# Second tile's attention taken behind the first tile's dot products, with the diagonal products on GpSimd and two groups of stores on SyncE

**Trace summary.** How to read it: one execution, slowest core, us unless ns; L and a number is a source line. 1 busy time by engine, 2 the same in 40 slices (tenths; PEclk the granted TensorE clock), 3 DMA queues, 4 the chain that set the end, 5 groups by cost and what they waited for, 6 DMA issues and landing times.

```text
span 2625.9 us, 31456 instructions
## 1 busy us (share of the span) xinstructions
PE 1837.9 (70%) x11629; PEld 1208.7 (46%) x11629; DVE 1092.6 (42%) x1948; ACT 417.1 (16%) x944; POOL 705.5 (27%) x600
## 2 busy tenths in 40 slices
PE   5899999988889953676739898674343306565574
PEld 2577777868868952565735565221111202211120
DVE  2200002515674497766670007316877870000014
ACT  0100000122272221435310110201100100000021
POOL 1000000000010024434363223345643662232234
PEclk9999999999999975877869999767656556777686
DMA  9999997444037689999999999999999999999998
GB/s 384 346 327 326 347 326 235 128 110 147 11 110 238 204 285 415 413 412 412 413 419 413 419 415 418 411 406 382 394 393 391 404 390 388 341 422 421 421 419 361
DMA packets 285414, 894.06 MB, mean 340 GB/s; under 512 B 26407, under 2 KB 160603, under 8 KB 212115
## 3 DMA queue, kind: packets, MB, share of 16 engines
q0 software_dynamic: 78384, 569.78, 53.5%
q1 hardware_dynamic: 178962, 296.36, 32.1%
q10 hardware_dynamic: 27916, 25.95, 3.0%
HBM read 883.35 MB, written 17.21 MB: 343 GB/s over the span
## 4 chain that ended last, share of the span: by engine, by line
DMA 40%; PE 34%; DVE 11%; POOL 6%; issue 4%; SPq 3%; ACT 1%; DVEq 0%; POOLq 0%; PEldq 0%; ACTq 0%
DMA sb_ring<-in_peer_u_dram,sb_dist 18%; DMA sb_ring<-in_peer_v_dram,sb_modT 18%; PE ps L426 14%; POOL sb_ring L2741 6%; DVE sb_ring L2186 4%; PE ps L2657 4%; PE ps L213 3%; PE ps L1938 2%; SPq L1429 2%; DMA sb_ring<-in_w_ada_dram 2%; SPq L1428 1%; PE ps L2369 1%; PE ps L777 1%; PE ps L787 1%; PE ps L2406 1%
## 5 line engine op out<-in xcount | busy, mean ns | idle before, releaser
L2186 DVE SCALAR_TENSOR_TENSOR sb_ring<-sb_ring,sb_pT 128x2048 f32<-128x2048 f32 x264 | 603.1, 2292 | 233.5 <-DMA sb_ring<-in_peer_u_dram,sb_dist 189.7
L2741 POOL DMA_INDIRECT sb_ring<-in_peer_u_dram,sb_dist x256 | 393.2, 1536 | 540.5 <-DVE sb_ring L2186 369.8
L2657 PE MATMUL ps<-sb_ring,sb_xT 128*32 128x512 f32 x2048 | 337.2, 757 | 183.5 <-DMA sb_ring<-in_peer_v_dram,sb_modT 181.2
L2741 POOL DMA_INDIRECT sb_ring<-in_peer_v_dram,sb_modT x256 | 253.0, 988 | 553.7 <-PE ps L2657 528.2
L426 PE MATMUL ps<-sb_hT,sb_ring 128*128 128x264 f32 x1600 | 360.3, 387 | 0.0
L426 PEld LDWEIGHTS ps<-sb_hT,sb_ring 128*128 128x128 f32 x1600 | 302.7, 190 | 63.6 <-issue 12.6
L2657 PEld LDWEIGHTS ps<-sb_ring,sb_xT 128*32 128x32 f32 x2048 | 51.1, 121 | 406.8 <-DMA sb_ring<-in_peer_v_dram,sb_modT 351.2
L2485 PE MATMUL ps<-sb_ident,sb_ring 128*128 128x128 f32 x512 | 105.7, 365 | 135.7 <-DMA sb_ring<-in_cache_cmp_kv_dram 110.3
L2485 PEld LDWEIGHTS ps<-sb_ident,sb_ring 128*128 128x128 f32 x512 | 79.6, 187 | 159.6 <-DMA sb_ring<-in_cache_cmp_kv_dram 128.7
L1735 PE MATMUL ps<-sb_work,sb_pT 128*64 128x512 f32 (+1 forms) x96 | 68.2, 803 | 109.2 <-ACT sb_work L1613 107.2
L2539 ACT ACTIVATE sb_pT<-ps 128x256 f32<-128x256 f32 x256 | 127.4, 659 | 99.9 <-PE ps L2485 99.7
(11 more groups left out here) (613 smaller groups left out, 2390.2 us busy)
## 6 DMA issues: line engine op xcount, KB each, us to landing
sb_ring<-in_w_ada_dram SPq DMA_DIRECT2D x48, 2048.0 KB, 10.3
sb_ring<-in_w_in_dram SPq DMA_DIRECT2D x26, 2048.0 KB, 14.3
sb_ring<-in_peer_wq_dram SPq DMA_DIRECT2D x18, 1024.0 KB, 14.6
sb_ring<-in_cache_cmp_kv_dram SPq DMA_DIRECT2D x68, 256.0 KB, 12.5
sb_ring<-in_w_out_dram SPq DMA_DIRECT2D x8, 2048.0 KB, 8.8
sb_ring<-in_cache_cmp_kv_dram ACTq DMA_DIRECT2D x60, 256.0 KB, 10.6
sb_ring<-in_w_out_dram SPq DMA_DIRECT2D x14, 1024.0 KB, 9.5
sb_pT<-in_peer_wq_dram SPq DMA_DIRECT2D x14, 1024.0 KB, 17.0
```

What stands on the lines that cost most here:

```text
L2186: dve.scalar_tensor_tensor(R3(rows), R3(rows), 1.0, h2r[t] if t < NT else R3(h2w), ALU.mult, ALU.mult, accum_out=(dots if t < NT else dots ...
L2657: mm = pe.matmul(bank(G % 2)[32 * q:32 * q + 32, :], w, rows[:, 512 * q:512 * q + 512], start=j == 0, stop=j == last)
L2741: pool.indirect_dma_start(rbuf[e % NBUF], None, io["peer_u" if kind == "u" else "peer_v"][0], bass.IndirectOffsetOnAxis(index, 0)).then_in ...
```

**Starting point.**

| what | value |
|---|---|
| median of three runs | 2629.49 us (2623.81 to 2630.97) |
| profiled execution, span | 2625.9 us |
| busy: PE, DVE, ACT, POOL | 1837.9, 1092.6, 417.1, 705.5 us |
| chain that ended last: DMA, PE, DVE, POOL | 40%, 34%, 11%, 6% |
| DMA over the whole span | 340 GB/s |
| `w_out` block of 2048 KB, issue to landing | 8.8 us (median of 8) |

**Task.**

```python
x = x + g1[:, None] * (mixed @ w_out)
h = rmsnorm(x, norm_ffn) * (1.0 + sc2[:, None]) + sh2[:, None]
...
q = (hb @ w_q).astype(f32).reshape(PEER_BLOCK, PEER_HEADS, 2, PEER_QDIM // 2)
...
best_s, best_j = lax.top_k(cand, PEER_TOPK)
eid = jnp.take_along_axis(cid, best_j, axis=-1)
gate = jax.nn.softmax(best_s, axis=-1)
act = jax.nn.gelu(jnp.einsum('nd,nhkd->nhk', hb.astype(f32), u_tab[eid].astype(f32)))
out = jnp.einsum('nhk,nhkd->nd', gate * act, v_tab[eid].astype(f32))
```

**Patch.**

- The attention turns of tile 1 leave their place. VectorE's part stands among the first 20 dot products of tile 0 (two dots to a turn), TensorE's and ScalarE's part ahead of the compression of the cache pages.
- What tile 1's attention still needs is kept: value rows and distances are copied or made by GpSimd in free columns of `pT`, and the query weights' third place moves to other columns, loaded in two halves.
- GpSimd makes the eight diagonal value products `vdiag` of the samples; SyncE issues the six key and value stores, ahead of the third `w_out` block.
- The gate of the delta output is one instruction for tile 0 and one for the rest, instead of one per head.
- All but the first part of the compression weights, and what follows them in SyncE's order, wait for the last attention output; the load places of the first two parts are swapped.

```diff
@@ -974,10 +974,10 @@
...
-        def dve_vdiag(dve, a):
+        def pool_vdiag(pool, a):
...
-                dve.wait_ge(sem("outer"), 2 * (a - 1))
-            dve.tensor_tensor(vdiag[a % 2], vrow.unsqueeze(1).to_broadcast([P, 4, P]), B2(fold[:, 4 * a:4 * a + 4], P), ALU.mult
+                pool.wait_ge(sem("outer"), 2 * (a - 1))
+            pool.tensor_tensor(vdiag[a % 2], vrow.unsqueeze(1).to_broadcast([P, 4, P]), B2(fold[:, 4 * a:4 * a + 4], P), ALU.mult
...
@@ -995,10 +995,9 @@
...
-        def dve_o_gate(dve, h):
-            dve.wait_ge(sem("o_normed"), HEADS)
-            dve.wait_ge(sem("z_ready"), 1)
-            dve.scalar_tensor_tensor(mix3[:, 8 + h, :], mix3[:, 8 + h, :], gnT, pT3[:, B_Z + h, :], ALU.mult, ALU.mult).then_inc(sem("delta_mixed"), 1)
+        def dve_o_gate(dve, lo, hi):
+            dve.scalar_tensor_tensor(mix3[:, 8:16, lo:hi], mix3[:, 8:16, lo:hi], gnT, pT3[:, B_Z:NBLK, lo:hi], ALU.mult, ALU.mult
+                                     ).then_inc(sem("delta_mixed"), 1)
...
@@ -1103,10 +1102,16 @@
...
-        score = [work[:, 4608:5128], work[:, 5128:5648], levels[:, 0:520]]
+        scores_at = [[work[:, 4608:5128], work[:, 5128:5648], levels[:, 0:520]],
+                     [work[:, 4608:5128], work[:, 5128:5648], work[:, 2048:2568]]]
+        score_of = lambda i: scores_at[i // HEADS][i % 3]
+        kept_rows = pT[:, 2112:3136].rearrange("p (t c d) -> p t c d", t=NT, d=HD)
+        dist_kept = pT[:, 3696:3952]
...
-        dist3, cdist3, cseen3 = v3(dist, 0, NT, T), v3(cdist, 0, NT, NCP), v3(cseen, 0, NT, NCP)
+        dist_of = [dist[:, 0:T], dist_kept]
+        cdist3, cseen3 = v3(cdist, 0, NT, NCP), v3(cseen, 0, NT, NCP)
+        value_rows = lambda t, kt, br, kh: kvr[:, kt, (6 if br == 0 else 10) + kh, :] if t == 0 else kept_rows[:, kt, 2 * br + kh, :]
...
@@ -1134,13 +1142,24 @@
...
+            pool.wait_ge(sem("step_rows_moved"), 1)
+            for a in range(8):
+                pool_vdiag(pool, a)
...
+            pool.wait_ge(sem("cmpk_ready"), 3)
+            for kt in range(NT):
+                for br in range(2):
+                    pool.tensor_copy(kept_rows[:, kt, 2 * br:2 * br + 2, :], kvr[:, kt, 6 + 4 * br:8 + 4 * br, :]).then_inc(sem("rows_kept"), 1)
+            pool_distances(pool, sem("dist_kept"), 1)
+        out_sems.update(win_copied=16 * NB, kv_out=96)
+
+        def sp_kv(sp):
+            sp.wait_ge(sem("kv_rows"), 9)
...
-                pool.dma_start(outs[name + "_p"][0, 0].rearrange("(t p) s h d -> p t (s h d)", p=P),
+                sp.dma_start(outs[name + "_p"][0, 0].rearrange("(t p) s h d -> p t (s h d)", p=P),
...
-                pool.dma_start(to.rearrange("b s h d -> b (s h d)"), kvs.rearrange("p c d -> p (c d)")[:, 512 * i:512 * i + 512]).then_inc(sem("kv_out"), 16)
-        out_sems.update(win_copied=16 * NB, kv_out=96)
+                sp.dma_start(to.rearrange("b s h d -> b (s h d)"), kvs.rearrange("p c d -> p (c d)")[:, 512 * i:512 * i + 512]).then_inc(sem("kv_out"), 16)
...
@@ -1197,51 +1216,66 @@
...
+            for i in range(HEADS):
+                if i + 2 < HEADS:
+                    pe_att_scores(pe, i + 2)
+                pe_att_turn(pe, i)
...
+        def pe_late_att(pe):
+            pe.wait_ge(sem("keyscores"), HEADS)
+            pe.wait_ge(sem("rows_out"), 8)
+            pe.wait_ge(sem("rows_kept"), 4)
+            pe_att_scores(pe, HEADS)
+            pe_att_scores(pe, HEADS + 1)
+            pe_ids(pe, 0)
+            pe.wait_ge(sem("ids_ready"), 1)
+            for i in range(HEADS, N_ATT):
+                if i + 2 < N_ATT:
+                    pe_att_scores(pe, i + 2)
+                pe_att_turn(pe, i)
+                if i > HEADS:
+                    pe_att_out(pe, i - 1)
+            pe_att_out(pe, N_ATT - 1)
@@ -1272,99 +1306,110 @@
...
+        def act_late_att(act):
+            act_att_exps(act, HEADS)
+            act_att_exps(act, HEADS + 1)
+            for i in range(HEADS, N_ATT):
+                act_att_turned(act, i)
+                if i + 2 < N_ATT:
+                    act_att_exps(act, i + 2)
+
...
+            for i in range(HEADS):
+                dve_att_scale(dve, i)
+                if i + 1 < 8:
+                    dve_added(dve, i + 1)
+                if i + 2 < HEADS:
+                    dve_att_tops(dve, i + 2)
+                if i == 4:
+                    dve.wait_ge(sem("o_normed"), HEADS)
+                    dve.wait_ge(sem("z_ready"), 1)
+                    dve_o_gate(dve, 0, P)
...
@@ -1400,9 +1445,10 @@
...
-        wq_tile = [ring[:, 2, :], ring[:, 3, :], pT[:, 0:SLOT]]
+        ring_wq = lambda j: ring[:, j, :].rearrange("p (k c n) -> p k c n", k=KD, c=2)
+        wq_tile = [ring_wq(2), ring_wq(3), pT3[:, 20:52, P:T].rearrange("p (k c) n -> p k c n", c=2)]
...
-        wq_full = lambda h: (items_before(2) + 32, items_before(3) + 32, 0)[h % 3] + 16 * (h // 3 + 1)
+        wq_full = lambda h: (items_before(2) + 32, items_before(3) + 32, 0)[h % 3] + (32 if h % 3 == 2 else 16) * (h // 3 + 1)
...
@@ -1486,7 +1533,8 @@
...
-            dve.wait_ge(sem("o_mm_att"), N_ATT)
+            dve_o_gate(dve, P, TC)
+            dve.wait_ge(sem("rows_kept"), 4)
...
@@ -1900,6 +1949,8 @@
...
+                    if m == 2:
+                        sp_kv(sp)
...
@@ -1928,8 +1984,8 @@
...
-            pe.wait_ge(sem("o_moved"), N_ATT)
-            pe.wait_ge(sem("delta_mixed"), HEADS)
+            pe.wait_ge(sem("o_moved"), HEADS)
+            pe.wait_ge(sem("delta_mixed"), 1)
...
@@ -2286,11 +2343,23 @@
...
+            dve_att_tops(dve, HEADS)
+            dve_att_tops(dve, HEADS + 1)
...
-            dve_dots(dve, 0, 4, SLOTS)
+            for i in range(HEADS, N_ATT):
+                n = 4 + 2 * (i - HEADS)
+                dve_att_scale(dve, i)
+                if i + 2 < N_ATT:
+                    dve_att_tops(dve, i + 2)
+                dve_dots(dve, 0, n, n + 1)
+                if i > HEADS:
+                    dve_att_move(dve, i - 1)
+                dve_dots(dve, 0, n + 1, n + 2)
+            dve_att_move(dve, N_ATT - 1)
+            dve_dots(dve, 0, 20, SLOTS)
...
@@ -2355,6 +2424,8 @@
...
+            pe.wait_ge(sem("o_moved"), N_ATT)
+            pe.wait_ge(sem("delta_mixed"), 2)
...
@@ -2463,6 +2534,8 @@
...
+                if n_ == 1:
+                    sp.wait_ge(sem("o_mm_att"), N_ATT)
...
@@ -2475,6 +2548,9 @@
...
+            pe.wait_ge(sem("score_read"), N_ATT)
+            pe.wait_ge(sem("pt_moved"), N_ATT)
+
...
@@ -2672,7 +2749,7 @@
...
-            pe_ids(pe, 0)
+            pe_late_att(pe)
...
```

More of the change, by code:

```diff
@@ L937, in old @@
             return r
-        w2b, hpart, hidp, ckTp, cvp, cmpk = old(256), old(256), old(32), old(16), old(256), old(2 * CMP * 17)
+        w2b, hpart, hidp, ckTp, cvp, cmpk = old(256), old(256), old(32), pT[:, 4752:4768], pT[:, 4768:5024], old(2 * CMP * 17)
         egb, krows, vrow = old(64), [old(P), old(P)], old(P)
@@ L1116, in full_at, with pool_distances @@
             eng.wait_ge(full[G % RING], full_base[G % RING] + 16 * (G // RING + 1))
+        def pool_distances(pool, c, t):
+            step(pool, c, pool.iota(dist_of[t], [[-1, T]], base=t * P, channel_multiplier=1, allow_small_or_imprecise_dtypes=True))
+            step(pool, c, pool.affine_select(out=dist_of[t], in_=dist_of[t], compare_op=ALU.is_ge, fill=FAR, base=t * P,
+                                             pattern=[[-1, T]], channel_multiplier=1))
         def pool_att_consts(pool):
             c = sem("att_consts")
+            pool_distances(pool, c, 0)
             for t in range(NT):
-                step(pool, c, pool.iota(dist3[:, t, :], [[-1, T]], base=t * P, channel_multiplier=1, allow_small_or_imprecise_dtypes=True))
-                step(pool, c, pool.affine_select(out=dist3[:, t, :], in_=dist3[:, t, :], compare_op=ALU.is_ge, fill=FAR, base=t * P,
-                                                 pattern=[[-1, T]], channel_multiplier=1))
                 step(pool, c, pool.iota(cdist3[:, t, :], [[-CMP, NCP]], base=t * P - (CMP - 1), channel_multiplier=1,
@@ L1198, in pe_kv @@
             pe.wait_ge(sem("q_scaled_att"), 1)
[L1200 to L1225, removed]
+            pe_att_scores(pe, 0)
+            pe_att_scores(pe, 1)
             pe_o_spread(pe, range(4, HEADS))
@@ L1228, in pe_kv @@
             pe.wait_ge(sem("o_normed"), HEADS)
[L1229 to L1234, removed]
-                if i >= 1:
[L1236 to L1241, removed]
+            for i in range(HEADS):
+                if i + 2 < HEADS:
+                    pe_att_scores(pe, i + 2)
+                pe_att_turn(pe, i)
+                if i >= 1:
+                    pe_att_out(pe, i - 1)
@@ L1242, in pe_kv, with pe_att_scores @@
                 if i + 2 < 8:
                     pe_outer(pe, i + 2)
-            outputs(N_ATT - 1)
+            pe_att_out(pe, HEADS - 1)
+        def pe_att_scores(pe, i):
+            t, h = divmod(i, HEADS)
```

(146 more changed lines are left out.)

**Estimate beforehand.** Bounds: VectorE's attention turns until 817 us, then TensorE's w_out product and queries, then full DMA queues from 970.77 us. 31 - 23 - 5 gave about 3 to 4 us gained: 2625 us, range 2602 to 2646 us.

**Effect.** The edit cost 2.8% of the run time.

The changed kernel took 2701.1 us (median of 4 runs, 2699.89 to 2705.5), the kernel before 2626.65 us beside it (2623.25 to 2630.97): 1.0284 times the time, 95% interval 1.0265 to 1.0304. It is slower by 74 us. The profiled execution after has a span of 2699.4 us against 2625.9 us.

A forecast was written before the change was run, and what follows sets the result against it.

The forecast's parts named there:

- a gain likelier than a loss: Whole kernel: faster by over 0.3% 0.40, within 0.3% 0.34, slower by over 0.3% 0.26.
- the dots could begin about 31 us earlier: Front of tile one's dot products: some 35 us freed, less 4 us, so the dots start about 31 us earlier.
- 782 us was expected: End of tile one's attention: last output at about 782 us without second-tile turns and five diagonal products, freeing some 35 us.
- 4 us were taken for the third block: Third w_out block: waits for stored states, which take 14.6 us to land and leave only about 4 us earlier.
- VectorE's turns among the dots: First 20 dots: turns become about 8 us, 79 us in all, gathering about 21 MB; 30 MB moved before.
- 9 MB at 413 GB/s: DMA during the first 79 us of dots: the missing 9 MB of traffic cost 23 us.
- the weights no longer loaded ahead: Compression weights held until the late attention is over: about 2 MB of w1 cost 5 us.
- the strongest way to the other side: Compressed pages start so late they end after the dots and the next stage waits: about 2645 us.

**Why the prediction was wrong.**

The main cause: the change lets the load of 48 of the samples' 64 compression weight blocks (3.1 MB) start only behind the late attention, at 1024 us, when the gathers for the dot products fill the DMA queues. There the two queues got turns packet for packet: between 1060 and 1155 us 4991 gather packets of 7.3 KB on average passed and 4749 packets of 0.65 KB. The cache pages behind this load came 134 us after its release, TensorE's compression of the pages ended at about 1457 us, 102 us after the last dot, and the next stage, the `peer_v` rows, waited for it. Put into the kernel before by itself, the late load cost 70 us; the whole change cost 74 us. With the same number of bytes read from the same moment in long pieces (rows of `w_out` in place of the weights) the kernel took 2644.7 us instead of 2701.1 us, and with the gathers held back until the weights had landed it took 2647.4 us.

Beside these counts the Trainium skill, "DMA: Bandwidth & Descriptors", section "Queues, rings and completion order", says that each DMA engine goes round its queues a packet at a time. The trace agrees on the turns: between 1080 and 1100 us 1076 gather packets passed and 1075 of SyncE's. The page has a typical packet hold 9 to 17 descriptors. Here, with the packet records from 1080 to 1140 us counted in steps of 0.3 us, the two queues never differ by more than 4 over all 16 DMA engines, so single pieces of 512 B went one for one with gathered rows of 8 KB, and the measurement decides.

Step by step:

- The prediction was 2625 us in a range of 2602 to 2646 us, with a gain likelier than a loss. The time was 2701.1 us, 55 us above it.
- It said that the dots could begin about 31 us earlier, counted to where the two opening maxima of the late attention start. Measured: 948.05 us against 970.77 us, 22.7 us; in the profiles of the other kernels with the moved attention it was 16.0 to 23.3 us. The first `w_out` product began at 784.07 us, where 782 us was expected. Then 4 us were taken for the third block, whose load waits for the stored states, on the ground that the store can leave about 4 us earlier. It left 2.5 us earlier and was done at 796.8 us, the load took 9.59 us, and TensorE idled 5.13 us for it. The first two pairs of blocks were also slower, 17.04 and 16.13 us against 14.56 and 14.29 us, at a mean granted clock of 0.84 and 0.90 of 2.4 GHz where it was 1.00 before. The prediction had no term for that.
- It said that VectorE's turns among the dots would hold 20 dots to 79 us, with 21 MB moved where 30 MB moved before. The late attention ended at about 1024 us, 76 us after the opening, and the stretches from 947 to 1025 us moved about 20 MB (28 us at 198, 25 at 280 and 25 at 289 GB/s). This step was right, up to its price: 9 MB at 413 GB/s are 22 us, where 23 us was put.
- It priced the weights no longer loaded ahead as about 2 MB at the full rate, 5 us. This is the step that failed. Before, SyncE issued them between 952 and 981 us, mostly while the gathers stood still: four parts of 256 to 832 KB landed in 4.6 to 8.0 us each, and only the last, of 960 KB, met the gathers and took 40.8 us. After, that part took 68.6 us, and the others met them too and took 16.9 to 69.3 us. What this load cost was set not by its bytes but by its packets, each of which let a gathered row pass. With 15 of the 48 blocks loaded early the time fell by 41 us, with the gathers held back for the load by 54 us, and with long pieces by 56 us, so the term was worth 50 us and more, and not 5 us.
- It named the strongest way to the other side: the compressed pages would start so late that they end after the dots, about 2645 us. That is what happened, but it was mis-sized by 56 us, since it was reckoned without the slow load. With long pieces the kernel stood at 2645 us, and the compression did end after the dots, by 15 us. That this equals the 2645 us of the prediction is in part luck, as no sum stood behind that number. With the gathers held back it stood at 2647 us, but there the dots ended last.
- What remains without the slow load is a loss of about 15 us (with long pieces 1.0056, interval 1.0036 to 1.0075). In the profiled execution with long pieces, of 2650.9 us, the first `peer_v` row was used 21.6 us later than before, at 1403.18 us against 1381.60 us. The trace divides this: the last dot ended at 1386.5 us, 6.8 us later than before, and the next stage then idled 15.3 us for the compression, where before it idled 0.4 us. For the 6.8 us the sizes fit: the opening stood 16.0 us earlier there, and the 10 MB that the starved gathers did not move are 24 us at 413 GB/s. No run takes these two apart, so that part is argued and not shown.

**What to carry to other kernels.**

A load that used to run in a quiet moment has a price that depends on what else is queued when it moves: count its packets against those of the stream it will meet, not its bytes against the full rate. When work is moved behind a stage, list every wait that is tied to its end, and follow each to what it feeds; here a load of 3 MB, issued by an engine that computes nothing, decided the time, and not the moved attention. In this kernel it paid to put the short pieces ahead of the stream of long ones (41 us for a third of them), to pause the stream for them (54 us) or to make them long (56 us).

**What the runs showed of the hardware.**

Where a queue of short packets met the full stream of gathers, about as many packets of each passed, whatever their size. In the changed kernel it was 4991 of the gathers to 4749 between 1060 and 1155 us, and 1076 to 1075, 1072 to 1073 and 1048 to 1048 in the 20 us stretches from 1080 to 1140 us, at 8 KB a gathered row and 512 B a piece. With the late load alone on the kernel before it was 5293 to 5297, and with long pieces 1899 to 2126, where the second queue carried 2.5 KB a packet. The kernel before shows it too, for the last part of the weights: 540 to 542 and 516 to 516 in the two stretches of 10 us from 1000 us.

It did not hold where the gathers did not fill the DMA engines: right after the release, from 1024 to 1040 us, 1813 short packets passed beside 544 of the gathers, whose packets took about 60% of the engines' time. With the gathers held back, 7516 packets, 5.15 MB, passed on the short queue in 22 us.

The queue also held up the engine that issued it: SyncE needed 65.95 us to issue the last four parts of the weights among the gathers, 8.76 us with the gathers held back and 4.35 us with long pieces.
